# First attention block: values held as weights, scaled probabilities streamed, convolution tiles evicted half a tile later

## The edit

The product of probabilities and values is turned round: values (64 columns) are the weights, the transposed probabilities are streamed (128 columns), the two heads write the two halves of the partitions, in banks 7 and 6 by turns. Its output is already features by queries, so the transposes of the output are gone. The normalising factor is worked out for each head pair, and ScalarE multiplies the probabilities by it ahead of their transposes. The attention has one more pipeline stage (scores, scale, transpose, product) and four score buffers in place of three, and its scores come last in a step, not first. A convolution tile is evicted after the hand-over that follows its second half, and weight splits come between the halves of a tile in place of ahead of them. The rows of the branch weights are permuted to the new order of heads.

```diff
@@ -64,6 +65,7 @@
 OFF_AT = [512, 896, 1152]
 OUT2_BANKS = [[0, 1, 4, 5], [2, 3, 6, 7]]
 STICK = [5, 7]
+OUT = [7, 6]
 TURN = [4, 5, 6]
 OFF = [0, 512, 896, 1152]
 HEADS = [0, 3, 1, 4, 2, 5]
...
@@ -263,30 +265,34 @@
         en.v(t)
 
     def conv():
+        full = None
         for c in range(4):
             for j, tile in enumerate((en.cc, en.cx, en.cb)):
+                if full:
+                    full(2)
+                tile(c, 0)
+                yield
                 slot(SLOT_CONV + 3 * c + j)
-                for half in range(2):
-                    tile(c, half)
-                    yield
+                tile(c, 1)
+                yield
+                full = partial(tile, c)
+        full(2)
 
     def attention():
-        for n in range(18):
+        for n in range(19):
+            if 1 <= n < 17:
+                en.norm(n - 1)
+            if 2 <= n < 18:
+                en.tr(n - 2)
+                en.cp(n - 2)
+            if n >= 3:
+                en.pv(n - 3)
+                if n % 4 == 2:
+                    en.ft((n - 6) // 4)
             if n < 16:
                 en.qk(n)
                 en.soft(n)
-            if 1 <= n < 17:
-                en.tr(n - 1)
-                en.cp(n - 1)
-            if n >= 2:
-                en.pv(n - 2)
-                if n % 4 == 1:
-                    en.fin((n - 2) // 4)
-            if n % 4 == 2 and n > 2:
-                en.ft((n - 3) // 4)
             yield
-        en.ft(3)
-        yield
 
     weave(conv(), (attention(), 0, 19 / 24))
     en.lower()
...
@@ -568,7 +574,7 @@
         Q = sb("Q", [P, 4, S], F, p1)
         K = sb("K", [P, S], F, p1)
         V = sb("V", [P, 4, 128], F, p1)
-        SC = sb("SC", [P, 3, 2, 256], F, p1)
+        sb("pad1", [P, 3 * S], F, p1)
         RST = sb("RST", [P, S], F, p1)
         MH = sb("MH", [P, 8, S], FR, p1)
         ML = sb("ML", [P, 8, S], FR, p1)
...
@@ -577,7 +583,7 @@
         ATL = sb("ATL", [P, 4, S], FR, p1)
         CVH = sb("CVH", [P, 4, S], FR, p1)
         CVL = sb("CVL", [P, 4, S], FR, p1)
-        AT = sb("AT", [P, 4, S], F, p1)
+        SC = sb("SC", [P, 4, 2, 256], F, p1)
         CA = sb("CA", [P, S], F, p1)
         CB = sb("CB", [P, S], F, p1)
         CC = sb("CC", [P, S], F, p1)
...
@@ -695,6 +701,10 @@
         def ls(qb, h):
             return small[:, 1, qb, h:h + 1]
 
+        def both(row, qb, i):
+
+            return small[:, row, qb, i:i + 5:4]
+
         def c4(ap):
             return ap.rearrange("p (c t) -> p c t", c=4)
 
...
@@ -836,8 +846,8 @@
 
             def tr(self, n):
                 qb, i = divmod(n, 4)
-                u, nb = n % 3, key_cols(qb)[1] // 128
-                self.wait_ge("ex", 2 * n + 2)
+                u, nb = n % 4, key_cols(qb)[1] // 128
+                self.wait_ge("psc", 2 * n + 2)
                 self.wait_ge("cp", n)
                 self.wait_ge("vev", 3)
                 self.wait_ge("par", 32)
...
@@ -851,23 +861,18 @@
                 qb, i = divmod(n, 4)
                 k0, kn = key_cols(qb)
                 nb = kn // 128
-                pt = SC[:, n % 3, :, :].rearrange("p j k -> p (j k)")
+                pt = SC[:, n % 4, :, :].rearrange("p j k -> p (j k)")
                 self.wait_ge("cp", n + 1)
                 self.wait_ge("vev", 5)
-                self.wait_ge("nrm", qb)
-                for j in range(2):
-                    h = i + 4 * j
-                    for c in range(nb):
-                        f = self.e.matmul(ps[7][:, h * 64:h * 64 + 64], pt[:, (j * nb + c) * 128:(j * nb + c + 1) * 128],
-                                          V[:, k0 // 128 + c, j * 64:j * 64 + 64], start=(c == 0), stop=(c == nb - 1))
+                self.wait_ge("alo", qb - 1)
+                self.wait_ge("rsc", 4)
+                for c in range(nb):
+                    for j in range(2):
+                        r = slice(64 * j, 64 * j + 64)
+                        f = self.e.matmul(ps[OUT[qb % 2]][r, i * 128:i * 128 + 128], V[:, k0 // 128 + c, r],
+                                          pt[:, (j * nb + c) * 128:(j * nb + c + 1) * 128], start=(c == 0),
+                                          stop=(c == nb - 1), skip_group_check=True)
                 f.then_inc(sems["av"], 1)
-
-            def ft(self, qb):
-                self.wait_ge("nrm", qb + 1)
-                self.wait_ge("alo", qb)
-                for k in range(4):
-                    f = self.e.transpose(ps[6][:, k * 128:(k + 1) * 128], AT[:, qb, k * 128:(k + 1) * 128], ID)
-                f.then_inc(sems["ft"], 1)
 
             def cc(self, c, half):
                 self.tile(SLOT_CONV + 3 * c, half, 2, 0)
...
@@ -1246,34 +1251,40 @@
                 for j in range(2):
                     h = i + 4 * j
                     self.wait_ge("tt", 2 * n + j + 1)
-                    p = SC[:, n % 3, j, 0:kn]
+                    p = SC[:, n % 4, j, 0:kn]
                     self.e.activation(p, p, ACT.Exp, bias=nm(qb, h), scale=-1.0,
                                       accum_out=ls(qb, h)).then_inc(sems["ex"], 1)
-
-            def fin(self, qb):
-                sk = small[:, 2, qb, :]
-                self.wait_ge("sk", 3 * qb + 1)
+                sk = both(2, qb, i)
+                self.wait_ge("sk", n + 1)
                 self.e.activation(sk, sk, ACT.Exp).then_inc(sems["skx"], 1)
 
+            def norm(self, n):
+                qb, i = divmod(n, 4)
+                kn = key_cols(qb)[1]
+                self.wait_ge("nrm", 2 * n + 2)
+                for j in range(2):
+                    p, h = SC[:, n % 4, j, 0:kn], i + 4 * j
+                    self.e.activation(p, p, ACT.Identity, scale=small[:, 2, qb, h:h + 1]).then_inc(sems["psc"], 1)
+
             def ft(self, qb):
-                self.wait_ge("ft", qb + 1)
-                self.e.copy(ATH[:, :, qb * 128:(qb + 1) * 128], c4(ps[6][:, :])).then_inc(sems["ahi"], 1)
+                self.wait_ge("av", 4 * qb + 4)
+                self.e.copy(ATH[:, :, qb * 128:(qb + 1) * 128], c4(ps[OUT[qb % 2]][:, :])).then_inc(sems["ahi"], 1)
 
             def cc(self, c, half):
-                if half:
+                if half == 2:
                     self.wait_ge("rsc", SCALED_CONV + 3 * c + 1)
                     self.e.activation(CA[:, :], CA[:, :], ACT.Identity,
                                       bias=par(PP_B + 10 + c)).then_inc(sems["cvc"], 1)
 
             def cx(self, c, half):
-                if half:
+                if half == 2:
                     self.wait_ge("cvp", c + 1)
                     self.wait_ge("cvz", c)
                     self.e.activation(CC[:, :], CB[:, :], ACT.Identity,
                                       scale=par(PP_CW + 3 * c + 2)).then_inc(sems["cvy"], 1)
 
             def cb(self, c, half):
-                if half:
+                if half == 2:
                     self.wait_ge("cvz", c + 1)
                     self.e.copy(CVH[:, c, :], CB[:, :]).then_inc(sems["cvh"], 1)
 
...
@@ -1642,41 +1653,37 @@
                     h = i + 4 * j
                     self.wait_ge("qk", 2 * n + j + 1)
                     self.wait_ge("vev", 1)
-                    self.wait_ge("av", n - 2)
-                    self.e.tensor_tensor_reduce(SC[:, n % 3, j, 0:kn], ps[3 + j][:, 0:kn],
+                    self.wait_ge("av", n - 3)
+                    self.e.tensor_tensor_reduce(SC[:, n % 4, j, 0:kn], ps[3 + j][:, 0:kn],
                                                 C[:, C_BAND + 256 - kn:C_BAND + 256], -0.125, nsink[:, h:h + 1],
                                                 ALU.add, ALU.min, nm(qb, h)).then_inc(sems["tt"], 1)
+                self.wait_ge("tt", 2 * n + 2)
+                self.e.tensor_tensor(both(2, qb, i), both(0, qb, i), nsink[:, i:i + 5:4],
+                                     ALU.subtract).then_inc(sems["sk"], 1)
+
+            def norm(self, n):
+                qb, i = divmod(n, 4)
+                sk = both(2, qb, i)
+                self.wait_ge("ex", 2 * n + 2)
+                self.wait_ge("skx", n + 1)
+                self.e.tensor_tensor(sk, sk, both(1, qb, i), ALU.add).then_inc(sems["nrm"], 1)
+                self.wait_ge("nrm", 2 * n + 1)
+                self.e.reciprocal(sk, sk).then_inc(sems["nrm"], 1)
 
             def cp(self, n):
                 w = 2 * key_cols(n // 4)[1]
                 self.wait_ge("t1", n + 1)
-                self.e.tensor_copy(SC[:, n % 3, :, :].rearrange("p j k -> p (j k)")[:, 0:w],
+                self.e.tensor_copy(SC[:, n % 4, :, :].rearrange("p j k -> p (j k)")[:, 0:w],
                                    ps[5][:, 0:w]).then_inc(sems["cp"], 1)
-
-            def fin(self, qb):
-                sk = small[:, 2, qb, :]
-                self.wait_ge("ex", 8 * qb + 8)
-                self.wait_ge("tt", 8 * qb + 8)
-                self.e.tensor_tensor(sk, small[:, 0, qb, :], nsink, ALU.subtract).then_inc(sems["sk"], 1)
-                self.wait_ge("skx", qb + 1)
```

(20 more changed lines are left out.)

## The computation

```python
# proj = rms_norm(x) @ w_in + b_in ; q, k, v, cb, cc, cx, ga, gc = split(proj)
# 8 query heads, 2 key/value heads, head size 64, blocks of 128 positions
scores = jnp.einsum("bnqhgd,bnkhd->bnhgqk", q, kw).astype(jnp.float32) * ATTN_SCALE
scores = jnp.where(mask[None, :, None, None], scores, -jnp.inf)      # window of 128
probs = jax.nn.softmax(jnp.concatenate([scores, sink], axis=-1), axis=-1)[..., :-1]
out = jnp.einsum("bnhgqk,bnkhd->bnqhgd", probs.astype(v.dtype), vw)
...
conv = cb * causal_depthwise_conv(cc * cx, conv_w[l])
merged = (jax.nn.sigmoid(ga) * jnp.einsum("bsc,cd->bsd", attn, w_attn_branch[l])
          + jax.nn.sigmoid(gc) * jnp.einsum("bsc,cd->bsd", conv, w_conv_branch[l]))
```

## Baseline

| | before |
|---|---|
| time, median of 3 runs | 1079.94 us (1078.91 to 1082.17) |
| the profiled execution's own time | 1079.5 us |
| its span | 1077.5 us |
| TensorE matmul (PE) busy | 1057.5 us, 98% |
| TensorE weight load (PEld) busy | 853.6 us, 79% |
| VectorE (DVE) busy | 621.3 us, 58% |
| ScalarE (ACT) busy | 444.7 us, 41% |
| chain that ended last | PE 92%, DVE 4%, ACT 1%, issue 1%, DMA 1% |
| granted TensorE clock | 0.999 |

### One profiled run, no edit

How to read it: one execution, slowest core, us unless ns; L and a number is a source line. 1 busy time by engine, 2 the same in 40 slices (tenths; PEclk the granted TensorE clock), 3 DMA queues, 4 the chain that set the end, 5 groups by cost and what they waited for, 6 DMA issues and landing times.

```text
span 1077.5 us, 13993 instructions
## 1 busy us (share of the span) xinstructions
PE 1057.5 (98%) x5474; PEld 853.6 (79%) x5474; DVE 621.3 (58%) x1179; ACT 444.7 (41%) x823; POOL 27.4 (3%) x41
## 2 busy tenths in 40 slices
PE   8999999999999999999999999999999999999997
PEld 7877778888878888888888888899877776666685
DVE  5457654444355665642566653642967873566757
ACT  5344332333345444421344442543444545566640
POOL 0000000000001100000000000200000000000000
PEclk9999999999999999999999999999999999999999
DMA  7421122322431823232232332243112121611012
GB/s 270 156 79 59 60 75 85 103 94 93 137 120 57 299 101 102 94 111 104 78 98 99 98 127 96 83 170 117 59 59 69 37 78 37 231 41 40 21 59 78
DMA packets 29103, 107.06 MB, mean 99 GB/s; under 512 B 3226, under 2 KB 3370, under 8 KB 28400
## 3 DMA queue, kind: packets, MB, share of 16 engines
q1 hardware_dynamic: 24864, 86.13, 23.8%
q0 software_dynamic: 4032, 19.96, 5.3%
q10 hardware_dynamic: 144, 0.10, 0.0%
HBM read 101.44 MB, written 7.36 MB: 101 GB/s over the span
## 4 chain that ended last, share of the span: by engine, by line
PE 92%; DVE 4%; ACT 1%; issue 1%; DMA 1%; SPq 0%; DVEq 0%; ACTq 0%
PE ps L715 26%; PE ps L717 25%; PE ps L716 25%; PE ps L1102 2%; PE ps L997 2%; PE ps L1136 2%; PE ps L1119 1%; PE ps L861 1%; PE ps L834 1%; PE ps L846 1%; PE ps L1069 1%; PE ps L1034 1%; PE ps L986 1%; PE ps L731 1%; DMA XT<-xt 1%
## 5 line engine op out<-in xcount | busy, mean ns | idle before, releaser
L715 PE MATMUL ps<-XH,whi 128*128 128x512 f32 (+1 forms) x864 | 338.1, 391 | 1.9 <-DVE XL L1553 1.9
L717 PE MATMUL ps<-XH,wlo 128*128 128x512 f32 (+1 forms) x864 | 328.1, 380 | 0.0
L716 PE MATMUL ps<-XL,whi 128*128 128x512 f32 (+1 forms) x864 | 327.7, 379 | 0.0
L1540 DVE TENSOR_TENSOR wlo<-raw,whi 128x1024 fp32r<-128x1024 f32 (+1 forms) x158 | 189.2, 1204 | 155.3 <-ACT whi L1199 155.0
L715 PEld LDWEIGHTS ps<-XH,whi 128*128 128x128 f32 x864 | 163.3, 189 | 42.3 <-issue 9.6
L1199 ACT CAST whi<-raw 128x1024 fp32r<-128x1024 f32 (+1 forms) x158 | 161.3, 1027 | 82.8 <-PE ps L717 57.3
L717 PEld LDWEIGHTS ps<-XH,wlo 128*128 128x128 f32 x864 | 163.3, 189 | 31.1
L716 PEld LDWEIGHTS ps<-XL,whi 128*128 128x128 f32 x864 | 163.6, 189 | 27.5 <-issue 0.2
L715 PE MATMUL ps<-whi,GH 128*128 128x512 f32 x176 | 68.8, 391 | 0.0
L716 PE MATMUL ps<-wlo,GH 128*128 128x512 f32 x176 | 68.5, 389 | 0.0
L717 PE MATMUL ps<-whi,GL 128*128 128x512 f32 x176 | 68.5, 389 | 0.0
(11 more groups left out here) (282 smaller groups left out, 1345.4 us busy)
## 6 DMA issues: line engine op xcount, KB each, us to landing
raw<-wp SPq DMA_DIRECT2D x150, 512.0 KB, 3.4
vec_dram<-row_dram POOLq DMA_DIRECT2D x1, 3072.0 KB, 13.0
H<-x POOLq DMA_DIRECT2D x1, 2048.0 KB, 8.1
x_dram<-H POOLq DMA_DIRECT2D x1, 2048.0 KB, 7.6
A<-w1c POOLq DMA_DIRECT2D x2, 1024.0 KB, 6.5
A<-x_dram POOLq DMA_DIRECT2D x1, 2048.0 KB, 14.0
y<-A SPq DMA_DIRECT2D x8, 256.0 KB, 2.0
raw<-wp SPq DMA_DIRECT2D x4, 402.0 KB, 4.6
```

The source lines that it names most:

```text
L715: self.e.matmul(o, ah, bh, start=start, stop=False)
L716: self.e.matmul(o, ah, bl, start=False, stop=False)
L717: return self.e.matmul(o, al, bh, start=False, stop=stop)
L1540: self.e.tensor_tensor(wlo[BUF[i]][:, 0:w], raw[i % NR][:, 0:w], whi[BUF[i]][:, 0:w].bitcast(F), ALU.subtract).then_inc(sems["lo"], 1)
```

## On the chip

New time over old: 0.9964, so close to no change.

| | before | changed |
|---|---|---|
| time, median | 1079.07 us (8 runs, 1078.43 to 1082.17) | 1075.84 us (8 runs, 1074.67 to 1078.97) |
| ratio to before | | 0.9964, 95% interval 0.9951 to 0.9978 |
| the same kernel in a second series | 1079.79 us | 1075.17 us, ratio 0.9962 (0.9950 to 0.9975) |

What follows compares the result with a forecast made beforehand. TensorE was taken to bound the stretch; 2.6 us from the product and 1.8 us from transposes, summed as 4.5 us, plus some idle time, gave 1079.94 - 4.6 = 1075.3 us, range 1073.2 to 1078.6.

Steps and rivals of the forecast that it cites:

- The bound: Between 66 and 149.5 us TensorE is busy 82.94 of 83.50 us, so only its time or a new wait counts.
- the 15 us forecast: Added ScalarE work from 32 scalings, some 15 us in all, leaving ScalarE under 50 of 83 us.
- the 5 us forecast: VectorE trades four wide multiplies for 48 tiny ones, some 5 us net.
- The price of the product: Eight records of probabilities times values take 0.59 us, not 0.81; twelve groups save 0.22 us each, 2.6 us.
- The transposes: Four sets of attention-output transposes leave TensorE, 0.46 us each, saving 1.8 us.
- the forecast's sum: TensorE savings from twelve product groups, 2.6 us, and four transpose sets, 1.8 us, given as 4.5 us.
- The waits: Each hand-over gets a full step more, so almost none of the added work falls on the path.
- the 0.56 us that TensorE idled: TensorE idle time in the stretch that may go too, as work behind it gains a stage of slack.
- bad case: Late scalings make TensorE wait about 0.5 us in some 16 steps, giving 1083.5 us; slower had chance 0.07.
- the greatest danger: VectorE's convolution chains, started before the attention step, delay its small operations and the scalings; 1083.5 us, slower 0.07.

## Looking back

### Why the prediction was right

**The main cause.** The change takes 4.3 us of work off TensorE, the engine that bounds this stretch, and the later eviction, with the weight splits that moved along with it, keeps the longer new chain of hand-overs from turning that into waiting. The stretch runs from the first convolution matmul to the first matmul of the attention branch. Two kernels in which TensorE never waits there show the work: the old attention with the late eviction takes 109.0 us, the new attention without its scalings 104.8 us (109.02 and 104.75). The kernel before spent 1.0 us on waits on top (110.0 us), the changed kernel spends 0.8 us on waits for the scalings (105.5 us). So 4.3 + 1.0 - 0.8 = 4.5 us. The whole kernel went from 1079.07 to 1075.84 us, 0.9964 of the time (0.9951 to 0.9978), and to 0.9962 in a second series. That the median came within 0.5 us of the forecast is in part luck: the forecast started from 1079.94 us, 0.9 us above the later median, and took off 4.6 us where the medians differ by 3.2 us (4.6 us in the second series).

**The bound: right.** The forecast said that TensorE is busy for 82.94 of 83.50 us in this part of the kernel, so that only its work counts. ScalarE got 13.8 us of work more in this stretch, near the 15 us forecast, and leaving the scalings out gives back only 0.8 us. VectorE got 1.3 us more and not the 5 us forecast, which made no difference to the end.

**The price of the product: right.** It was read from the same form in the second block: 0.59 us for eight records against 0.81 us. The changed kernel shows 0.58 to 0.59 us. With the product turned back alone, the stretch grew by 2.0 us and the median by 2.7 us, against 2.6 us forecast; the 0.8 us of waits for the scalings disappeared in return, and against a kernel without any waits the stretch was 2.8 us longer.

Why the new form is cheaper is not settled. With the two heads issued one after the other and not in turns, the group takes the same 0.59 us. In both orders the records start in pairs, one pair 0.11 us after the other, and each record streams 128 columns; with 128 columns of weights and 64 streamed they start singly, one every 0.11 us. So what the new form saves is that two records go side by side in the time of one. The Trainium skill, "TensorE: Matmul & The Clock Gate", section "LDWEIGHTS (loading the stationary operand)", says that a weight load takes as many nanoseconds as it has columns, divided by 1.2. For 128 columns that rule gives 107 ns, and the 0.11 us between the old form's records agree; for 64 columns it gives 53 ns, which the new form shows only as the mean of a pair and so does not confirm. Whether the loads or the streamed columns set the 0.11 us of a pair stays open: no run changed the width of the weights with all else the same.

**The transposes: right in kind, too high in size.** They were put at four times 0.46 us, 1.8 us. The 0.46 us came from a single step in which the product ahead of the transposes took 0.91 us; in the other two places of that kind it took 0.84 us, and in the kernel with the late eviction alone all three took 0.84 us, so 0.07 us of the 0.46 was not the transposes' own. They take 0.36 us, or 0.39 us with what they add to their neighbour: some 1.5 us. Added to the changed kernel as pure extra work they lengthened the stretch by 1.4 us; they took 2.2 us there, three of the four sets 0.59 us and not 0.36 beside their new neighbours, and 0.8 us of waits vanished behind them. So the work removed was 4.3 us where the forecast's sum had 4.5. The new order within a step, which the forecast did not price, nearly cancels: a step now begins 0.23 us after the last convolution matmul and not 0.32 us, while its transposes take 0.04 us more and the first convolution matmul behind it 0.02 us more.

**The waits: the total was right, the reason was not.** The forecast expected almost none, because each hand-over has a full step more to come in, and took off 4.6 us: its sum of 4.5 and 0.1 of the 0.56 us that TensorE idled. (Its bad case, 16 waits of 0.5 us, comes to 1083.3 us on the forecast and not to 1083.5.) In fact 1.0 us of old waits went and 0.8 us of new ones came, which cancels but for 0.2 us. And the extra step alone does not keep waits away. With the new attention, which has it, and tiles evicted at once, the stretch takes 109.0 us, TensorE is idle for 3.3 us, and the gain shrinks to 1.0 us of stretch (the whole kernel to 0.9988, 0.9979 to 0.9998). Evicted at once, a tile blocks VectorE just when TensorE enters an attention step, and the factors for the next step, half a tile later, wait behind a chain of 3.8 us (138.18 to 141.98 us in that kernel). Evicted after the hand-over, the attention work of that step is done first. In the old attention, whose chain from Exp to transposes has no factors and no scaling in it, the same move was worth 1.0 us and no more.

The forecast named as the greatest danger that the convolution chains, now ahead of an attention step, would hold up VectorE's small operations. In the runs it is the other way round: with the new attention, putting the chains there, and the splits between the halves, is worth 3.5 us. A remnant of the danger is real, though. Of the two largest waits left in the changed kernel, one stands behind such a chain (118.49 us in its second execution) and one behind a weight split (139.47 us), 0.8 us with all the small ones, against the 8 us that it was given.

The parts do not add up: late eviction is worth 1.0 us with the old attention and 3.5 us with the new one, and the new attention is worth 1.0 us with early eviction and 3.5 us with late. The splits were moved together with the eviction each time, and one of the four waits under early eviction, the shortest, stands behind a split and no eviction; how the 3.5 us divide between the two moves was not tested.

### What to carry to other kernels

Where one engine is saturated, price a new form of matmul by the distance between starts of the same form elsewhere in the trace, and take several places, since one of them may hold a wait. When work moves from the saturated engine to the others, look at what stands ahead of it in their queues: the same operations cost 0.8 us or 4.2 us of waiting, by whether VectorE's chains of up to 3.8 us were issued half a tile later or earlier (with the weight splits moved along). Two parts of a change that lean on each other have to be tested in all four combinations.

### What the runs showed of the hardware

TensorE's granted clock differed between executions at the same place and with the same idle time: from 1005 to 1010 us the kernel before and the changed kernel each kept TensorE busy for 3.43 of 5 us, and the first held 1.00 while the second fell to 0.86 and 0.79 (the latter from 1010 to 1015 us). In all, the span of the changed kernel was 1077.0 us in one profiled execution and 1072.3 us in another, as far apart as the change is worth. The Trainium skill, "TensorE: Matmul & The Clock Gate", section "The HAM clock gate (the "warmup" mystery)", calls the number of slow matmuls at a kernel's start variable from run to run; the traces agree, with a clock of 0.73 and 0.84 between 10 and 20 us in two executions of the changed kernel. Such a row can be too high near the start: the kernel before has 1.00 there, and yet its matmuls start 0.43 us apart up to 13.61 us and 0.23 us apart behind it. The distance between starts is the safer reading.

In these kernels the product's records whose weights have 64 columns start in pairs, one pair 0.11 us after the other with 128 columns streamed, whether the two heads are issued in turns or one after the other. With 128 columns of weights and 64 streamed they start singly, 0.11 us apart.
